# One row tile loop for embedding, norm and first unit, with weights laid out per partition

**Profiler page.** The page is one execution under the profiler, slowest core; times in us unless marked ns, Lnnn a source line. Parts: engine busy times, 40 slices in busy tenths (PEclk is TensorE's granted clock), DMA queues, the critical chain, the costliest instruction groups (busy, mean ns, idle before and its releaser), DMA issues.

```text
span 2800.1 us, 52040 instructions; the slowest of 8 cores (2761.4 to 2800.1 us)
## 1 busy us (share of the span) xinstructions
PE 2344.5 (84%) x17507; PEld 1270.8 (45%) x17507; DVE 1513.3 (54%) x2960; ACT 1208.4 (43%) x1755; POOL 923.0 (33%) x1159
## 2 busy tenths in 40 slices
PE   3788888878999959996777888888689998599957
PEld 3455555533444424454344555455334444244633
DVE  3676764554354653334756777555634547333356
ACT  5466656654212432223555666666522125212143
POOL 4344455540101122223433444554411111322341
PEclk9899999989999969998999999999899999799989
DMA  7555555624534236786444444466255332559853
GB/s 165 59 58 58 58 58 61 70 28 73 119 38 40 56 118 229 207 257 218 88 131 58 58 58 58 58 69 84 17 99 96 41 35 74 169 206 243 270 163 121
DMA packets 209215, 291.71 MB, mean 104 GB/s; under 512 B 154544, under 2 KB 163264, under 8 KB 200256
## 3 DMA queue, kind: packets, MB, share of 16 engines
q0 software_dynamic: 177888, 211.82, 44.0%
q1 hardware_dynamic: 31072, 76.56, 7.6%
HBM read 336.86 MB, written 97.62 MB: 155 GB/s over the span
## 4 chain that ended last, share of the span: by engine, by line
PE 67%; DVE 12%; issue 9%; DMA 5%; ACT 4%; POOL 2%; DVEq 0%; another core or an unknown queue 0%; ACTq 0%; POOLq 0%; SPq 0%
PE PSa L684 11%; PE PSa L1158 10%; PE PSa L1546 5%; PE PSa L1525 5%; PE PSa L1515 5%; PE PSa L1163 5%; PE PSa L878 3%; PE PSa L1620 3%; DMA wsl<-w_branch 3%; PE PSa L831 3%; PE PSa L820 2%; PE PSa L1174 2%; PE PSa L885 2%; DVE PR L639 2%; PE PSa L594 1%
## 5 line engine op out<-in xcount | busy, mean ns | idle before, releaser
L684 PE MATMUL PSa<-wsl,hT 128*128 128x384 bf16 x2048 | 433.1, 343 | 46.6 <-DVE x_sb L700 13.2
L1158 PE MATMUL PSa<-hT,wsl 128*128 128x512 bf16 x1536 | 371.4, 386 | 23.4 <-DMA wsl<-w_branch 21.6
L1190 ACT ACTIVATE TB<-PSa 128x512 bf16<-128x512 f32 x192 | 114.6, 597 | 462.4 <-PE PSa L1158 455.5
L854 ACT ACTIVATE x_sb<-PSa 128x1024 bf16<-128x1024 f32 x224 | 226.8, 1026 | 146.2 <-PE PSa L831 106.8
L684 PEld LDWEIGHTS PSa<-wsl,hT 128*128 128x128 bf16 x2048 | 179.4, 102 | 198.0 <-issue 128.1
L847 ACT ACTIVATE x_sb<-PSa 128x1024 bf16<-128x1024 f32 x224 | 225.9, 1024 | 81.7 <-PE PSa L820 80.6
L1158 PEld LDWEIGHTS PSa<-hT,wsl 128*128 128x128 bf16 x1536 | 151.4, 99 | 212.1 <-issue 37.7
L698 DVE COPY TFa<-PSa 128x256 f32<-128x256 f32 x256 | 107.9, 422 | 249.3 <-PE PSa L684 248.8
L1163 PE MATMUL PSa<-yT,wsl 128*128 128x512 bf16 x768 | 200.0, 383 | 0.0
L788 POOL TENSOR_TENSOR R<-x_sb 128x520 bf16<-128x520 f32 (+1 forms) x160 | 169.2, 1087 | 61.2 <-PE PSa L885 61.1
L1138 POOL DMA_DIRECT2D wsl<-w_in x48 | 42.5, 886 | 432.9 <-PE PSa L1163 414.4
(11 more groups left out here) (274 smaller groups left out, 4316.0 us busy)
## 6 DMA issues: line engine op xcount, KB each, us to landing
wgu_s<-moe_w_gu POOLq DMA_DIRECT2D x16, 2048.0 KB, 22.1
wsl<-w_in POOLq DMA_DIRECT2D x96, 256.0 KB, 5.9
x_sb<-x SPq DMA_DIRECT2D x8, 2048.0 KB, 12.0
wdn_s<-moe_w_dn POOLq DMA_DIRECT2D x16, 1024.0 KB, 30.0
y_s<-PR SPq DMA_DIRECT2D x28, 512.0 KB
h_s<-yT SPq DMA_DIRECT2D x32, 256.0 KB, 2.6
x_s<-x_sb SPq DMA_DIRECT2D x4, 2048.0 KB, 7.0
x_sb<-x_s SPq DMA_DIRECT2D x4, 2048.0 KB, 10.6
```

The lines of the kernel that those rows point to most:

```text
L684: ins = e.matmul(bk[:, 0:384], hT[:, k, tsl(t)], wv[:, k, 0:384], start=(k == 0), stop=(k == 7))
L854: e.activation(P, PSa[:, b0:b0 + 2, :].rearrange("p b c -> p (b c)"), AF.Exp, scale=0.125).then_inc(*e_act.up(li, u, i))
L1158: ins = e.matmul(pb[bg], wv[:, k, :], hT[:, k, qsl(q)], start=(k == 0), stop=(k == 7))
```

**Timings so far.**

| what | us |
|---|---|
| time, median of 3 runs (lowest, highest) | 2818.96 (2815.54, 2825.93) |
| the profiled execution, span of its slowest core (core 4) | 2800.1 |
| spans of the 8 cores in it | 2761.4 to 2800.1 |
| busy PE, DVE, ACT, POOL | 2344.5, 1513.3, 1208.4, 923.0 |
| first attention exponential of layer 0 and of layer 1 starts at | 95.32, 1481.77 |
| the last expert rows of layer 0 and of layer 1 go out at | 1300.03, 2673.97 |
| branch stage of layer 0, first long matmuls in the chain, starts at | 658.51 |

**Reference program.**

```python
for l in range(DEPTH):
    h = rms_norm(x, attn_norm_g[l])
    proj = h @ w_in[l]
    u_pool, dq, dk, dv, fq, fk, fv, fz, gz = jnp.split(proj, split_idx, axis=-1)
    y_pool = pool_mixer(u_pool, pool_w[l], pool_scale[l])
    # 4 heads of differential attention (QK norm, rotary), 8 heads of forgetting attention
    ...
    branches = jnp.stack([y_pool, y_diff, y_fox], axis=2)
    br = jnp.einsum('bsnc,ncd->bsnd', branches, w_branch[l])
    gates = jax.nn.sigmoid(gz.reshape(B, S, N_BRANCH, D))
    x = x + jnp.sum(gates * br, axis=2) @ w_out[l]

    hf = rms_norm(x, ffn_norm_g[l]).reshape(B * S, D)
    y = hierarchical_moe(hf, ...)          # top-2 of 4 experts in the top-1 of 4 groups
    x = x + y.reshape(B, S, D)

    hp = rms_norm(x, ple_norm_g[l])
    x = x + jax.nn.sigmoid(hp @ w_ple_gate[l]) * (p[l] @ w_ple[l])
```

**Change tried.** The two loops of the last part become one loop over row tiles (17 periods). A period does both column halves of one tile's embedding, the norm ahead of it for a later tile, and, in layer 0, the norm of layer 1 and the projection of unit 0 for earlier tiles. The 30 lead steps are gone: at the start of the program 12 periods do norm and unit 0, and the last 4 tiles' norm and 6 tiles' projections lie in the first attention steps; in layer 1 they are 2 and 2. Sigmoid, product and sum of the embedding work on 1024 columns at once. Unit 0 has its own weights buffer and its own row buffers. In layer 1 its raw rows are copied by ScalarE, and the roots of its QK norm are taken by GpSimd. The x tiles are first loaded in pieces of 1, 1, 2, 4, 5 and 3 tiles. Three gather buffers stand for six. The weights other than the experts' are rearranged on the host, so that each partition reads one contiguous run, and each unit or branch slot is one transfer. The forget gate's sums move from step 2 to step 46.

```diff
@@ constants and inputs
-NY = 6
+NY = 3
...
-    w_in_d = din("w_in", [NL, D, INW])
...
+    w_unit_d = din("w_unit", [NL, 8, 128, 3072])
+    w_mix_d = din("w_mix", [NL, 24, 128, 1536])
+    w_pin_d = din("w_pool_in", [NL, 4, 128, 1024])
+    w_fz_d = din("w_forget", [NL, 128, 64])
...
+        X_FIRST = ((0, 0, 1), (1, 1, 1), (2, 7, 2), (4, 9, 4), (8, 2, 5), (13, 13, 3))
+        X_SPOT = {t0 + i: (n, at + i) for n, (t0, at, many) in enumerate(X_FIRST) for i in range(many)}
+        X_SPILL = ((0, 4), (4, 8), (8, 12), (12, 14), (14, 16))
...
-        LEAD = 30
...
+        FIRST = {0: 12, 1: 17}
+        UNIT1_FROM = {0: 6, 1: 8}
+        N_PERIOD = {0: {t: t for t in range(12)}, 1: {t: t + 3 for t in range(14)}}
+        N_STEP = {0: {12: 0, 13: 1, 14: 2, 15: 3}, 1: {14: 1, 15: 5}}
+        P_PERIOD = {0: {t: t + 2 for t in range(10)}, 1: {t: t + 3 for t in range(14)}}
+        P_STEP = {0: {10 + i: i for i in range(6)}, 1: {14: 3, 15: 7}}
+        K_PERIOD = {0: {0: 9}, 1: {0: 9, 1: 13}}
+        K_STEP = {0: {1: 1, 2: 8, 3: 14}, 1: {2: 2, 3: 16}}
+        Z_PERIOD = {0: {0: 6, 1: 10}, 1: {0: 7, 1: 11, 2: 15}}
+        Z_STEP = {0: {2: 2, 3: 6}, 1: {3: 8}}
+        SUM_PERIOD = {0: {0: 6, 1: 10}, 1: {0: 7, 1: 11, 2: 15}}
+        SUM_STEP = {0: {2: 3, 3: 7}, 1: {3: 9}}
+        QN_PERIOD = {0: {0: 7, 1: 11}, 1: {0: 8, 1: 12, 2: 16}}
...
+        def period_jobs(kind, s_):
+            jobs = [("N", 0, t) for t in those(N_PERIOD[kind], s_)]
+            jobs += [("P", 0, t, half) for t in those(P_PERIOD[kind], s_) for half in range(2)]
+            jobs += [("Z", 0, g) for g in those(Z_PERIOD[kind], s_)]
+            return jobs + [("K", 0, g) for g in those(K_PERIOD[kind], s_)]
+
...
+            first = [("N", 0, t) for t in those(N_STEP[kind], n)]
+            first += [("P", 0, t, half) for t in those(P_STEP[kind], n) for half in range(2)]
+            first += [("Z", 0, g) for g in those(Z_STEP[kind], n)]
...
+        def first_act(e):
+            e.wait_ge(*const_pool.at(2))
+            e.activation(invf[:], invf[:], AF.Exp, scale=-math.log(500000.0) / 8.0).then_inc(*rope_act.up("invf"))
+            norm_square(e, 0, 0, 0)
+            norm_square(e, 0, 0, 1)
+            for i, table_ in enumerate((sin_t, cos_t)):
+                e.wait_ge(*rope_dve.at(i, 5))
+                e.activation(table_[:], angr[i], AF.Sin).then_inc(*rope_act.up(i))
+            for s_ in range(FIRST[0]):
+                if s_ >= 1:
+                    norm_square(e, 0, 0, s_ + 1)
+                for t in those(N_PERIOD[0], s_):
+                    norm_copy(e, 0, 0, t)
+                for g in those(SUM_PERIOD[0], s_):
+                    square_act(e, 0, 0, g)
...
+        def first_pe(e):
+            for s_ in range(FIRST[0]):
+                for job in period_jobs(0, s_):
+                    job_pe(e, 0, job)
...
+        def unit0_load(e, li):
+            e.dma_start(out=W0, in_=w_unit_d[li, 0].rearrange("p (k c) -> p k c", k=8)).then_inc(*w0_load.dma(li))
...
         def unit_load(e, li, u):
-            w_in_v = w_in_d[li].rearrange("(k p) c -> p k c", p=128)
-            oq, ok, ov = (O_FQ, O_FK, O_FV) if u >= 4 else (O_DQ, O_DK, O_DV)
-            j = u % 4
...
-            e.dma_start(out=wv[:, :, 0:128], in_=w_in_v[:, :, oq + j * 128:oq + (j + 1) * 128]).then_inc(*sem.dma(use, 0))
-            e.dma_start(out=wv[:, :, 128:256], in_=w_in_v[:, :, ok + j * 128:ok + (j + 1) * 128]).then_inc(*sem.dma(use, 1))
-            e.dma_start(out=wv[:, :, 256:384], in_=w_in_v[:, :, ov + j * 128:ov + (j + 1) * 128]).then_inc(*sem.dma(use))
+            e.dma_start(out=w_view(use, 8, 3072), in_=w_unit_d[li, u].rearrange("p (k c) -> p k c", k=8)).then_inc(*sem.dma(use))
...
+        def raw_act(e, li, t):
+            bk = pb[job_bank(li, "P", 0, t)]
+            g = t // 4
+            if t % 4 == 0 and g >= 2:
+                e.wait_ge(*p_qk.at(li, 0, g - 2))
+            e.wait_ge(*p_mm.at(li, 0, t))
+            e.copy(raw_rows(0, g)[:, 256 * (t % 4):256 * (t % 4) + 256], bk[:, 0:256])
+            e.copy(Vd0[:, t, 0:128], bk[:, 256:384]).then_inc(*p_raw0.up(li, 0, t))
...
+        def root_pool(e, li, g):
+            ss, rs = group_sums(g)
+            if g >= 2:
+                e.wait_ge(*p_qn.at(li, 0, g - 2))
+            e.wait_ge(*p_sum.at(li, 0, g))
+            e.tensor_scalar(rs, ss, 1.0 / 64, EPS, ALU.mult, ALU.add).then_inc(*p_rs0.up(li, 0, g, 0))
+            e.wait_ge(*p_rs0.at(li, 0, g, 0))
+            e.tensor_tensor(rs, rs, mhalf[:].to_broadcast([128, 16]), ALU.pow).then_inc(*p_rs0.up(li, 0, g, 1))
...
-                    e.dma_start(out=wv[:, 0:8, :], in_=w_in_v[:, :, O_GZ + n * D + dch * 128:O_GZ + n * D + (dch + 1) * 128]).then_inc(*sem.dma(use, 0))
-                    e.dma_start(out=wv[:, 8:12, :], in_=w_br_d[li, n].rearrange("(k p) d -> p k d", p=128)[:, :, dch * 128:(dch + 1) * 128]).then_inc(*sem.dma(use))
+                    e.dma_start(out=wv, in_=w_mix_d[li, b].rearrange("p (k c) -> p k c", k=12)).then_inc(*sem.dma(use))
...
+        def combine_load(e, li, t):
+            if t >= NY:
+                e.wait_ge(*x_moe.at(li, t - NY))
+            e.indirect_dma_start(out=yg[t % NY], out_offset=None, in_=y_s, in_offset=bass.IndirectOffsetOnAxis(ap=pos_u[:, t:t + 1], axis=0)).then_inc(*yg_load[t % NY].dma(li, t))
...
+        def embed_gate_pe(e, li, t):
+            e.wait_ge(*hT_done.at(li, 2, t))
+            if t:
+                e.wait_ge(*lg_act.at(li, t - 1))
+            for cg in range(2):
+                use = ("ple", li, cg)
+                wv = w_view(use, 8, 4096)
+                if t == 0:
+                    e.wait_ge(*wsl_load[slot_no[use] % 2].at(use))
+                for k in range(8):
+                    ins = e.matmul(pb[cg], hT[:, k, tsl(t)], wv[:, k, :], start=(k == 0), stop=(k == 7))
+            ins.then_inc(*lg_mm.up(li, t))
...
+        def embed_value_pe(e, li, t):
             if t == 0:
-                e.wait_ge(*wsl_load[slot_no[use] % 2].at(use))
-            if cg == 0:
-                e.wait_ge(*hT_done.at(li, 2, t))
-            if pc >= 0:
-                e.wait_ge(*lg_act.at(li, pc, pt))
-            for k in range(8):
-                ins = e.matmul(pb[ba], hT[:, k, tsl(t)], wv[:, k, :], start=(k == 0), stop=(k == 7))
-            ins.then_inc(*lg_mm.up(li, cg, t))
-            if cg == 0 and t == 0:
                 e.wait_ge(*wp_load.at(li))
-                e.wait_ge(*pt_act.at(li, NT - 1))
-            if pc >= 0:
-                e.wait_ge(*lp_dve.at(li, pc, pt))
-            for k in range(2):
-                ins = e.matmul(pb[bb], PT[:, k, tsl(t)], WP[:, k, cg * 512:(cg + 1) * 512], start=(k == 0), stop=(k == 1))
-            ins.then_inc(*lp_mm.up(li, cg, t))
...
+            e.activation(GATE[t % 2], PSa[:, 0:2, :].rearrange("p b c -> p (b c)"), AF.Sigmoid).then_inc(*lg_act.up(li, t))
...
+            e.tensor_tensor(GATE[t % 2], GATE[t % 2], PSa[:, 2:4, :].rearrange("p b c -> p (b c)"), ALU.mult).then_inc(*lp_dve.up(li, t))
...
+        def embed_add_dve(e, li, t):
+            e.wait_ge(*lp_dve.at(li, t))
+            e.tensor_tensor(x_sb[:, t, :], x_sb[:, t, :], GATE[t % 2], ALU.add).then_inc(*x_ple.up(li, t))
...
         def last_part_pe(e, li):
-            for t in range(NT):
-                embed_turn_pe(e, li, t)
-            for s_ in range(NT + 2):
-                if s_ >= 2:
-                    embed_pe(e, li, 0, s_ - 2)
-                if 1 <= s_ <= NT:
-                    norm_turn(e, li, 2, s_ - 1)
             nxt = li + 1 < NL
-            for s_ in range(NT + 4 if nxt else NT):
+            norm_turn(e, li, 2, 0)
+            for s_ in range(NT + 1):
+                jobs = period_jobs(1, s_) if nxt else []
+                for job in jobs:
+                    if job[0] == "N":
+                        job_pe(e, li + 1, job)
+                if s_:
+                    embed_gate_pe(e, li, s_ - 1)
+                    embed_value_pe(e, li, s_ - 1)
+                if s_ + 1 < NT:
+                    norm_turn(e, li, 2, s_ + 1)
                 if s_ < NT:
-                    embed_pe(e, li, 1, s_)
-                if nxt and 2 <= s_ < NT + 2:
-                    norm_turn(e, li + 1, 0, s_ - 2)
-                if nxt and s_ >= 4:
-                    forget_logit_pe(e, li + 1, s_ - 4)
+                    embed_turn_pe(e, li, s_)
+                for job in jobs:
+                    if job[0] != "N":
+                        job_pe(e, li + 1, job)
...
         def last_part_act(e, li):
-            for t in range(NT):
-                e.wait_ge(*pt_mm.at(li, t))
-                e.copy(PT[:, :, tsl(t)], pbb(2 + t % 2)[:, 0:256].rearrange("p (k c) -> p k c", k=2)).then_inc(*pt_act.up(li, t))
-            for s_ in range(NT + 2):
+            nxt = li + 1 < NL
+            norm_square(e, li, 2, 0)
+            norm_square(e, li, 2, 1)
+            norm_copy(e, li, 2, 0)
+            for s_ in range(NT + 1):
```

(160 more changed lines are left out.)

625 lines of the change are left out of this document (332 added, 293 removed).

**Predicted.** TensorE was taken to bound most of the span, but to idle in chains where the change acts. Gains of 35, 16, 22 and 17 us sum to 90, less 8 for waits: 2737 us, range 2695 to 2788.

**Effect.** Run time went down by 1.5%.

The kernel after takes 2772.75 us (median of 4 runs), the kernel before 2822.44 us in the same comparison. The ratio is 0.9848, with a 95% interval of 0.98 to 0.9895: 43 us less (30 to 56). The forecast was 2737 us, 82 us less. Some executions are disturbed (one of four of each kernel here) and are left out of the ratios and of the ranges that follow, and the last two experiments kept too few others for a ratio and are compared by stages of their traces. The kernel before took 2815.54 to 2825.93 us here, but 2791.87 to 2830.82 in the comparison of the first four experiments and 2792.43 to 2804.88 in that of the last two, where the kernel after was not run again. So the 43 us hang on one comparison.

A forecast was written before the change was run, and what follows sets the result against it.

The forecast's parts named there:

- the sign: Whole kernel: faster by over 0.5% at chance 0.89, within 0.5% at 0.05, slower by over 0.5% at 0.06.
- the largest term: Last expert rows to layer 1's first exponential: 182 us falls to 147, a gain of 35 us.
- The branch stages: Branch stage's wait of 21.6 us for its weights: with contiguous weights, 17 us of it gained.
- the last loop of layer 1: Layer 1's last part: 5.9 us for 17 periods, some 110 us instead of about 126, a gain of 16.
- the start of layer 0: Program start: first exponential at 65 us instead of 95.3, less 8 given back, a gain of 22 us.
- the 8 us given back: Program start: 8 us lost again to the norms and projections left to the first steps.
- attention of layer 1: First attention steps: 8 us taken off for returning waits, where keys of the next group must arrive in time.

The follow-up runs named there:

- the last two experiments: Kernel after with forget sums at step 14 (layer 1 attention 566.5 us), or layer 1's unit 1 projection from step 6 (566.3), against 570.6.
- the first four experiments: Kernel after with square moved, 512-byte weight runs, whole norm first, or layer 1's unit 0 behind the loop: 0.9817, 0.9931, 0.9885, 0.9955 to the kernel before.

**Why the forecast had the sign and the largest term right, and nearly twice the size.**

**The main cause of the measured gain** is that the norm of layer 1 and the projection of unit 0 are done inside the one loop over row tiles and no longer behind it: from the first embedding gate of layer 0 to the first exponential of layer 1 the median core takes 132.5 us where it took 165.7, 33.2 less. Before, 42.4 us of this stood behind the last gate, most of it the lead steps that projected unit 0 alone. After, the loop takes 127.5 us instead of 123.4, and only 5.1 us follow it. TensorE's idle time in the stretch fell from 46.8 to 16.8 us on core 2. With unit 0's projection put back behind the loop alone, 12.7 of the 33.2 us were lost. The other 20.5 stayed; that they come from merging the two loops is argued from where they lie, since no run kept two loops. The forecast put the stretch from the last expert rows to the first exponential at 147 us, from 182, by adding up VectorE's durations per tile and waits to 8.2 us a period. It came to 149.5, from 182.5 (medians of the cores), with a mean period of 8.0 us. Here it was right in size, and in that three chains one after the other had left TensorE idle.

**The branch stages** give 7.7 and 11.6 us, 19.3 together, where 17 were forecast from a wait of 21.6 us. With the weights put back in runs of 512 bytes, and still one transfer per slot, the stages took 321.5 and 328.1 us instead of 317.8 and 317.0, and TensorE waited 14.4 us for them again. So most of this gain is the layout in long runs. Each of these short runs is read as 512 bytes of float32 and written as 256 bytes of bf16, and the profile counts 85984 packets under 512 B, against 12256 with contiguous weights. GpSimd was busy 1.01 us with each issue instead of 0.53. The Trainium skill, DMA: Bandwidth & Descriptors, Specifications, gives 512 B as the least transfer for line rate. The trace agrees with it if the size is counted as the profile counts it; no run here tells the 512 bytes read from the 256 bytes written.

**The step that failed by its sign: the last loop of layer 1.** The forecast took 5.3 us of VectorE work per tile, added waits up to 5.9, and counted 110 us from the last expert rows to the end instead of 126, a gain of 16. It became 134.4 us, and the loop within it 9.0 us longer (109.6 against 100.6). The loop's period is 7.26 us, and that is a ring through two in-order queues, ScalarE's and VectorE's: gathered sum, square, sigmoid, product, sum, scaling, gathered sum. The sigmoid's input had been ready for 2.5 us; it only stood behind the square of a tile three further on. With the square put behind the sigmoid and the copy, and nothing else changed, the loop took 91.9 us and the period 5.81, close to the 5.9 of the forecast. So the forecast was off in that it priced a period by one engine's work and a small wait, and did not follow the order of the queues. Even with the better order the stretch from the last expert rows to the end took 116.7 us, a gain of 9.7 and not 16: the forecast had allowed some 10 us for filling and the store, and 24.8 us stood outside the loop.

**The second: the start of layer 0.** The forecast put the first exponential at 65 us, 30 earlier, and gave back 8 for the norms and projections left to the first steps. It came at 77.9, 16.6 earlier, and the first 12 steps took 46.0 us instead of 29.4, which is all of the 16.6 us again. Attention of layer 0 grew by 20.7 us in all, and the branch stage began 4 us later than before, which is within the spread of kernels that are alike up to there (653 to 659 us). With all 16 norms and projections ahead of the first step, the first exponential came 25 us later, attention took 26.5 us less, and the branch stage began at the same time (660 against 659 us). Beginning attention during the norm bought nothing in layer 0. The term that failed is the 8 us given back, which measured 16.6, and the 65 us, which measured 77.9. That the first exponential stood later may have to do with x: the chain of the kernel after waits for the fifth piece of x, five tiles, which takes 20.38 us. The fourth piece is issued only when unit 0's weights have landed, and the fifth 3.9 us behind it, with four small transfers between. This is read from the chain (core 2: start, us, what) and was not tried.

```profile
4.08 13.69 DMA PR<-w_unit
17.84 0.38 SPq L2039
...
21.73 20.38 DMA x_sb<-x
```

**The third: attention of layer 1** grew by 18.0 us; the forecast had 8 for waits that come back in the first steps of attention. The growth lies in steps 12 to 48 (78.0 us against 68.6), 48 to 72 (42.1 against 39.9) and 144 to 264 (213.1 against 204.6), while the first 12 became shorter (26.3 against 29.0). Two parts were tried. Unit 1's projection, spread from step 6 instead of 8, took steps 36 to 48 from 34.0 us back to 28.3 and gave the stage 4.3 us. The forget gate's sums, at step 14 instead of 46, gave the stage 4.1 us, but only about 1 of it where the sums stand, and nothing in layer 0, where they had only moved the cost. The kernels that changed nothing in this stage measured 569.3 to 571.2 us, so both are more than that spread, each in one profiled execution. In the steps from 144 to 264 TensorE has the same 1771 matmuls. Core 2, before and then after:

```profile
1737.78:1941.74 203.96, 175.06 (x1771) 104.14 (x1772) 113.75 (x234) 131.46 (x175) 103.11 (x98) 0.97 0.57 70
...
1721.11:1936.12 215.01, 184.94 (x1771) 107.83 (x1772) 114.87 (x235) 131.77 (x175) 97.54 (x94) 0.91 0.41 66
```

Over the cores the median granted clock there was 0.97 before and 0.91 after; in the six kernels that differ from the kernel after in one thing it was 0.92 to 0.93 (210.0 to 212.4 us). In layer 0 it was 0.94 before and 0.95 after, and the same steps took 209.1 and 207.6 us. So about 8.5 us of the growth go with a lower clock at the same matmuls. Why layer 1 had the higher clock there before, and lost it, stays open.

**The sum.** Of the 82 us forecast, 35 + 17 stood in terms that came as sized (33.2 + 19.3). The start of layer 0 had 22 and came to -4, the last loop had 16 and came to -9, and attention of layer 1 took 18 where 8 were allowed for: 61 us missed, which leaves the profiled pair with some 22 us (28.5 by its slowest cores). The timed pair differs by 43, inside the forecast's range. That is in part luck: a gain of 22 or 28.5 us, taken from the 2819 us of the kernel before, is 2797 or 2790.5 us and outside a range that ended at 2788.

**What to carry to other kernels.**

In a loop that several in-order queues share, follow one cycle of waits through all of them, and compare its length with the busiest engine's work. Where it is longer, look for an operation whose input is ready and that stands behind one that waits; here a change of their order gave 17.7 us for two moved lines. A stage that starts earlier because part of the work ahead of it was moved into its first steps has gained nothing if these steps grow by as much: time the end of the stage, and not its start. Weights that are read once per slot are worth laying out so that each partition reads one run, where a wait for them shows on TensorE.

**What the runs showed that was not expected.**

VectorE's scaling of a tile took 2.83 us instead of 1.28 in the merged loop while GpSimd multiplied two tensors from SBUF for unit 0's keys (core 4 of the kernel after, VectorE and GpSimd):

```profile
1366.26 2.83 DVE L518 SCALAR_TENSOR_TENSOR TB<-x_sb,sn,TFa 128x1024 bf16<-128x1024 f32 x1
1369.01 1.47 DVE L1777 TENSOR_TENSOR x_sb<-x_sb,yT 128x1024 f32<-128x1024 f32 x1
```

```profile
1365.22 2.79 POOL L896 TENSOR_TENSOR R<-R,qkg 128x768 bf16<-128x768 f32 x1
1367.97 1.43 POOL L899 TENSOR_TENSOR R<-R 128x128 bf16<-128x128 f32 x1
```

Both are drawn out: L896 took 1.85 us in another place (at 1501.73 us of the same core) and L899 0.44. The Trainium skill, SBUF — State Buffer, SBUF: two separate sides, says of the port pair that VectorE and GpSimd share: "The shared pair is an **exclusive lock**, not a bandwidth split". The rows agree: each of the two long operations lasts about as long as both undisturbed ones in turn (1.28 + 1.85 us), and the ends alternate, L896 at 1368.01, the scaling at 1369.09, L899 at 1369.40 and the gathered sum at 1370.48. The mean of the scaling in this stretch is 1487 ns for one group, where the kernel before had 1284, so it costs little beside the 7.2 us per tile that the forecast had counted for VectorE.
